# Tile 0's last embedding and final norm: spread over tile 1's attention and feed forward, or directly behind tile 0's own feed forward

## What was changed

Tile 0 goes through the phases `last` and `final_norm` directly behind its feed forward, as tile 1 does; everything of tile 0 that stood in tile 1's attention, `mixers_out` and feed forward is removed, with `last_turned`. Tile 0's three weight pieces (5 MB) stand in the stream right behind its feed forward's.

```diff
--- before.py
+++ after.py
@@ -243,8 +243,6 @@
             enter_cols(f"n_in{tt}", a["w_in_2"][0], [0, 512, 1024, 1304, 1816, 2328, 2600])
             for s in "kv":
                 enter(f"w1{tt}{s}", a[f"cmp_w1_{s}_2"][0].rearrange("(j p) n -> p j n", p=P))
-            if tt == 1:
-                enter_ple2(0)
             enter_cols(f"n_out{tt}", a["w_out_2"][0], [0, 512, 1024])
             for i in range(len(ffe) - 1):
                 enter(f"ffg{tt}{i}", cols(a["ffn_w_gate_2"][0], ffe[i], ffe[i + 1]))
@@ -252,8 +250,7 @@
             for cb in range(2):
                 for i, (k0, k1) in enumerate(((0, 8), (8, 16), (16, 22))):
                     enter(f"ffd{tt}{cb}{i}", cols(a["ffn_w_down_2"][0], cb * 512, cb * 512 + 512)[:, k0:k1, :])
-            if tt == 1:
-                enter_ple2(1)
+            enter_ple2(tt)
 
         enter_ple(1, "10")
         enter_tail(0)
@@ -1872,11 +1869,8 @@
                     if tt == 0:
                         phase(weigh, 6)
                     phase(ffn, (tt,), with_pool=by_pool(tt))
-                    if tt == 0:
-                        phase(last_turned, tt)
-                    else:
-                        phase(last, (tt,), with_pool=True)
-                        phase(final_norm, (tt,), with_pool=True)
+                    phase(last, (tt,), with_pool=by_pool(tt))
+                    phase(final_norm, (tt,), with_pool=by_pool(tt))
 
         def mixers_in(block, st, tt, QT, NG, kept):
             KS, VS, CT, CH, STB, QBD, AM, HID, KCMP, VCMP, CWT, POST, BIAS = (kept[k] for k in (
@@ -2317,62 +2311,6 @@
             FC = sb("NFC", [P, NH, 3], F32, st)
             MIXO = [sb(f"MIXO{i}", [P, 3, HD], F32, st) for i in range(2)]
             groups = [(1, 0, n, "s", 0, bias_at), (0, 2 * n, nc, "s", n, seen_at), (2, n, n, "w", 0, bias_at)]
-            PTT = sb("PTT0", [P, 2, P], F32, st)
-
-            def pe_last_gate(i):
-
-                if tt == 0 or i >= NH:
-                    return
-                cb, part = i // 4, i % 4
-                if part == 0:
-                    PE.wait_ge(*landed(f"ple2_gate0_{cb}"))
-                w = slot_of(f"ple2_gate0_{cb}")
-                for k in range(2 * part, 2 * part + 2):
-                    last = mul(XP[:, cb * 512:cb * 512 + 512], XT[:, k, 0:P], w[:, k, :], k == 0, k == KD - 1)
-                if part == 3:
-                    last.then_inc(*tick("last_gate"))
-                    released[place[f"ple2_gate0_{cb}"]] = now("last_gate")
-
-            def pe_last_input(i):
-
-                if tt == 0:
-                    return
-                if i == 0:
-                    b = job("pt0")
-                    if turn("pt0") > 1:
-                        PE.wait_ge(bank_free("pt0"), turn("pt0") - 1)
-                    for j in range(2):
-                        last = tr(b[:, j * P:(j + 1) * P], PIN[:, 2, 0, j * P:(j + 1) * P], ident)
-                    last.then_inc(bank_ready("pt0"), 1)
-                if i == 4:
-                    PE.wait_ge(*landed("ple2_proj0"))
-                    PE.wait_ge(bank_free("pt0"), turn("pt0"))
-                if i in (4, 6):
-                    half = i // 2 - 2
-                    w = slot_of("ple2_proj0")
-                    name = f"p{half}0"
-                    b = job(name)
-                    if turn(name) > 1:
-                        PE.wait_ge(bank_free(name), turn(name) - 1)
-                    for k in range(2):
-                        last = mul(b[:, :], PTT[:, k, :], w[:, k, half * 512:half * 512 + 512], k == 0, k == 1)
-                    last.then_inc(bank_ready(name), 1)
-                    if half == 1:
-                        weight_read("ple2_proj0", name)
-
-            def act_last_input(i):
-
-                if tt == 0:
-                    return
-                if i == 0:
-                    A.wait_ge(bank_ready("pt0"), turn("pt0"))
-                    copy(A, PTT[:, :, :], result("pt0")[:, 0:T].rearrange("p (k t) -> p k t", k=2)).then_inc(bank_free("pt0"), 1)
-                if i in (4, 6):
-                    half = i // 2 - 2
-                    name = f"p{half}0"
-                    A.wait_ge(bank_ready(name), turn(name))
-                    copy(A, Y[:, 0, half * 512:half * 512 + 512], result(name)[:, :]).then_inc(bank_free(name), 1)
-
             @block.tensor
             def _(pe):
                 for i in range(NH + 2):
@@ -2389,8 +2327,6 @@
                         if turn(f"w{h}") > 1:
                             PE.wait_ge(bank_free(f"w{h}"), turn(f"w{h}") - 1)
                         mul(b[:, 0:n], q, KS[r, 1, g, 0:n], True, True).then_inc(bank_ready(f"w{h}"), 1)
-                    pe_last_input(i)
-                    pe_last_gate(i)
                     if 1 <= i <= NH:
                         h = i - 1
                         pe.wait_ge(*nth("probs_ready", h + 1))
@@ -2445,7 +2381,6 @@
                         copy(A, PTC[h % 2][:, :], b[0:nc, T:T + P]).then_inc(bank_free(f"ts{h}"), 1)
                         if not by_pool(tt):
                             take_window(A, h)
-                    act_last_input(i)
 
             @block.vector
             def _(dve):
@@ -2514,11 +2449,6 @@
             @block.scalar
             def _(act):
                 take_turn(A, "yt", XT, xt_split(tt)[0])
-                if tt == 1:
-                    for cb in range(2):
-                        g = XP[:, cb * 512:cb * 512 + 512]
-                        A.wait_ge(S("last_gate"), cb + 1)
-                        A.activation(g, g, ACT.Sigmoid, scale=rms_cells(0)[0]).then_inc(*tick("last_gated"))
 
             @block.vector
             def _(dve):
@@ -2557,8 +2487,6 @@
                         weight_read(f"ff{s}{tiles[-1]}{e}", f"{s}{e}{tiles[-1]}")
                     if e > 0:
                         turn_step(e - 1)
-                    if e == 2 and tiles == (1,):
-                        pe_vector("fin", "fin0")
                 for cb in range(2):
                     bs = {}
                     for tt in tiles:
@@ -2605,31 +2533,7 @@
                         A.activation(SG[tt][e % 2][:, 0:wide[e]], result(f"g{e}{tt}")[:, 0:wide[e]], ACT.Silu, scale=rms_cells(tt)[0]).then_inc(bank_free(f"g{e}{tt}"), 1)
                     if e >= 1:
                         take_step(e - 1)
-                    if e == 2 and tiles == (1,):
-                        A.wait_ge(*nth("first_tile_sum", 1))
-                        act_rms("fin0", (0,), root=False)
                 take_step(steps - 1)
-
-            def close_first(e):
-
-                cells, _ = rms_cells(0)
-                if e == 1:
-                    V.wait_ge(S("last_gated"), 2)
-                    V.tensor_tensor(Y[:, 0, :], Y[:, 0, :], XP[:, :], ALU.mult).then_inc(*tick("dve_step"))
-                    V.wait_ge(*now("dve_step"))
-                    V.tensor_tensor(X[:, 0, :], X[:, 0, :], Y[:, 0, :], ALU.add).then_inc(*tick("first_tile_sum"))
-                    V.wait_ge(*now("first_tile_sum"))
-                if e == 3:
-                    V.wait_ge(*nth("fin0_sq", 1))
-                    V.tensor_scalar(cells, cells, 1.0 / D, EPS2, ALU.mult, ALU.add).then_inc(*tick("fin0_var"))
-                    V.wait_ge(*now("fin0_var"))
-                    V.wait_ge(*nth("fin0_rstd", 1))
-                    for i in range(2):
-                        s = slice(i * 512, (i + 1) * 512)
-                        V.scalar_tensor_tensor(Y[:, 0, s], X[:, 0, s], cells, dve_vector("fin0", i), ALU.mult, ALU.mult).then_inc(*tick("out_ready"))
-                    V.wait_ge(*now("out_ready"))
-                    for i in range(2):
-                        V.sem_inc(bank_free(f"fin0{i}"), 1)
 
             @block.vector
             def _(dve):
@@ -2643,24 +2547,11 @@
                         V.scalar_tensor_tensor(g, result(f"u{e}{tt}")[:, 0:wide[e]], rms_cells(tt)[0], g, ALU.mult, ALU.mult).then_inc(*tick("gated"))
                         V.wait_ge(*now("gated"))
                         V.sem_inc(bank_free(f"u{e}{tt}"), 1)
-                    if tiles == (1,):
-                        close_first(e)
                 for tt in tiles:
                     add_to_x((f"d0{tt}", f"d1{tt}"), tt, 14)
 
             pool_rms(block, "ffn", tiles)
-            if tiles == (1,):
-                block.gpsimd(lambda pool: pool_power("fin0_var", 1, "fin0_rstd", rms_cells(0)[0]))
-
-
-        def last_turned(block, st, tt):
-
-            @block.tensor
-            def _(pe):
-                pe_turn(PE, "xt", X, None, tiles=(tt,))
-
-            block.scalar(lambda act: act_rms_early("ple", "ple", tt))
-            block.vector(lambda dve: dve_rms_early("ple", "ple", tt))
+
 
         def last(block, st, tiles):
             pool_rms(block, "ple", tiles)
```

## The computation

```python
def second_block(x, p, ...):                      # one layer
    h = rms_norm_2(x, mix_norm_g[i])
    ...                                           # attention, convolution, gated linear attention
    x = x + jnp.concatenate([y_nsa, y_conv, y_gla], axis=-1) @ w_out[i]
    h = rms_norm_2(x, ffn_norm_g[i])
    x = x + (jax.nn.silu(h @ ffn_w_gate[i]) * (h @ ffn_w_up[i])) @ ffn_w_down[i]
    gate = jax.nn.sigmoid(rms_norm_2(x, ple_norm_g[i]) @ ple_w_gate[i])
    x = x + (p[i] @ ple_w_proj[i]) * gate         # the last embedding
    return rms_norm_2(x, final_norm_g)            # the final norm
```

## Baseline

| | before |
|---|---|
| median of 3 runs | 2221.89 us (2220.96 to 2223.92) |
| the profiled execution | 2225.2 us, span 2223.4 us |
| busy, share of the span | PE 68%, PEld 39%, DVE 65%, ACT 15%, POOL 44% |
| granted TensorE clock, mean | 0.805 |
| DMA | 761.67 MB, mean 343 GB/s |

### Its profile

One profiled execution on the slowest core, in us unless ns is written; L12 is line 12 of the kernel. 1 busy time (PEld: TensorE's weight loads), 2 busy tenths in 40 slices (PEclk: granted clock), 3 DMA queues, 4 the chain that ended last, 5 costly groups with the idle time before them and its releaser, 6 DMA issues. The chain is left out here.

```text
span 2223.4 us, 17110 instructions
## 1 busy us (share of the span) xinstructions
PE 1519.0 (68%) x5266; PEld 877.1 (39%) x5266; DVE 1453.3 (65%) x3161; ACT 325.8 (15%) x777; POOL 986.4 (44%) x1059
## 2 busy tenths in 40 slices
PE   8988600477655469766764987465666655889997
PEld 7447600233334145323533543263532232555453
DVE  1237899788788855888887578877887666243101
ACT  1220100111111111111111111111310000123101
POOL 0001477677755555766555577643455441000000
PEclk9989855789876689987666999677578877899998
DMA  7336999999999999999999999999899999663771
GB/s 264 77 121 227 399 409 409 392 409 409 389 403 396 404 404 384 408 398 393 396 406 405 393 406 409 389 399 390 295 363 401 399 399 398 226 233 114 254 275 57
DMA packets 268532, 761.67 MB, mean 343 GB/s; under 512 B 21310, under 2 KB 46605, under 8 KB 267802
## 3 DMA queue, kind: packets, MB, share of 16 engines
q0 software_dynamic: 147456, 536.94, 61.6%
q1 hardware_dynamic: 120986, 223.64, 28.2%
HBM read 757.88 MB, written 2.62 MB: 342 GB/s over the span
## 5 line engine op out<-in xcount | busy, mean ns | idle before, releaser
L924 POOL DMA_INDIRECT ROWS<-in_peer_u,IDX x512 | 482.9, 943 | 445.0 <-DVE ROWS L969 297.2
L969 DVE SCALAR_TENSOR_TENSOR ROWS<-ROWS,XP 128x1024 f32<-128x1024 f32 x512 | 606.8, 1215 | 53.1 <-DMA ROWS<-in_peer_u,IDX 45.6
L924 POOL DMA_INDIRECT ROWS<-in_peer_v,IDX x512 | 489.2, 955 | 307.4 <-DVE XP L973 112.2
L973 DVE SCALAR_TENSOR_TENSOR XP<-ROWS,GATE,XP 128x1024 f32<-128x1024 f32 x316 | 405.9, 1284 | 190.4 <-DMA ROWS<-in_peer_v,IDX 186.3
L288 PE MATMUL bank<-ring,XT 128*128 128x512 f32 (+6 forms) x928 | 405.2, 595 | 58.4 <-DMA ring<-in_ffn_w_up 31.4
L288 PE MATMUL bank<-ROWS,DG 128*128 128x512 f32 x774 | 370.9, 636 | 87.7 <-DMA ROWS<-in_peer_v,IDX 82.4
L288 PEld LDWEIGHTS bank<-ring,XT 128*128 128x128 f32 x928 | 190.4, 216 | 253.0 <-issue 184.6
L288 PEld LDWEIGHTS bank<-ROWS,DG 128*128 128x128 f32 x774 | 154.5, 205 | 297.0 <-issue 184.2
L288 PE MATMUL bank<-XT,ring 128*128 128x128 f32 (+2 forms) x1504 | 200.6, 298 | 38.1 <-DMA ring<-in_w_in 20.3
L288 PEld LDWEIGHTS bank<-XT,ring 128*128 128x128 f32 (+1 forms) x1504 | 193.3, 202 | 49.7 <-DMA ring<-in_w_in 21.3
L371 POOL TENSOR_TENSOR stat<-stat,CN 128x1 f32<-128x1 f32 x6 | 3.3, 548 | 338.7 <-DVE stat L1827 136.2
(11 more groups left out here) (385 smaller groups left out, 1487.8 us busy)
## 6 DMA issues: line engine op xcount, KB each, us to landing
ring<-in_peer_w_q SPq DMA_DIRECT2D x16, 2048.0 KB, 19.0
ring<-in_ple_w_gate SPq DMA_DIRECT2D x10, 2048.0 KB, 20.0
ring<-in_ffn_w_gate SPq DMA_DIRECT2D x8, 2048.0 KB, 15.5
ring<-in_ffn_w_up SPq DMA_DIRECT2D x7, 2048.0 KB, 19.5
ring<-in_a_w_in SPq DMA_DIRECT2D x6, 2048.0 KB, 10.3
ring<-in_w_in SPq DMA_DIRECT2D x6, 2048.0 KB, 27.2
ring<-in_ffn_w_down SPq DMA_DIRECT2D x6, 2048.0 KB, 30.2
ROWS<-in_peer_u,IDX POOLq DMA_INDIRECT x512, 12.6
```

Source lines behind the costliest of these rows:

```text
L924: G.indirect_dma_start(ROWBUF[slot(n, c)][:, :], None, tables[table], bass.IndirectOffsetOnAxis(IDX[:, tt, c:c + 1], axis=0)).then_inc(row ...
L969: V.scalar_tensor_tensor(row, row, 1.0, XP[:, :], ALU.mult, ALU.mult, accum_out=ACTV[:, tt, c:c + 1]).then_inc(row_used, 1)
L973: V.scalar_tensor_tensor(XP[:, :], row, gate, XP[:, :], ALU.mult, ALU.add).then_inc(row_used, 1)
```

## Timing with the edit

The kernel now needs 0.84% more time.

| | before | changed |
|---|---|---|
| median | 2221.42 us (2219.04 to 2227.22, 10 runs) | 2240.28 us (2236.46 to 2243.83, 9 runs) |
| ratio to before, 95% interval | | 1.0084 [1.0074, 1.0094] |
| the profiled execution | 2225.2 us, span 2223.4 us | 2238.73 us, span 2237.0 us |
| granted TensorE clock, mean | 0.805 | 0.796 |

What follows compares the result with a forecast made beforehand. It took pass 7 and tile 1's attention, bound by TensorE, to lie on the path that sets the end. 2221.9 + 24 added - 20 given back made about 2226; it predicted 2226.5 us, range 2220.5 to 2233.

Steps and rivals of the forecast that it cites:

- 20 us given back in tile 1's attention and feed forward: Matmuls, projection, norm-vector work and transposes leaving, gross 25 us, less 5 us for softmax waits and a later clock.
- The added work: In pass 7, tile 0's whole embedding and norm: 20.7 us on top, plus about 3 us through ScalarE, some 24 us.
- an estimate of 3 us for tile 0's way through ScalarE: Tile 0's roots on ScalarE with a table load, and X turned on ScalarE alone: about 3 us more.
- The gate weights: Tile 0's gate weights should land just in time, as their transfers compete with the last gathers; no size given.
- The norm vector in the feed forward: Leaves the feed forward: TensorE time 15.84 - 13.74 = 2.1 us saved.
- The attention: Tile 1's attention, TensorE busy 48.46 of 49 us: gate matmuls of 18.5 us and projection of 1.9 us leave.
- The 5 us taken off for a later clock and for waits on the softmax chain: Tile 1's attention without filler waits more, mainly in first heads, and its clock may rise later: 25 us becomes 20.
- The side case of a low clock: If the clock stays low in tile 1's attention, the whole kernel takes some 2235 us; no chance given.

## Review

### Why the prediction was wrong

The prediction was 2226.5 us (2220.5 to 2233), slower by 0.2%, as the balance of 24 us added behind tile 0's feed forward and 20 us given back in tile 1's attention and feed forward (2221.9 + 24 - 20 is 2225.9, which it put 0.6 us higher). The measured time is 2240.28 us, 18.9 us slower than before. The direction was right; the size was not, and one term is the reason. Filler means here the gate and projection matmuls of tile 0's embedding that stood between tile 1's attention heads; pass 7 is the last pass over tile 1's gathered rows.

**Main cause.** The embedding and norm of tile 0 add 21.9 us to the critical path ahead of the sum of pass 7, and the removal of the filler from tile 1's attention gives back only 1.0 us, because TensorE then runs all of the attention at 1.2 GHz, where before it ran at 2.4 from 12 us into it. The kernel before with just the filler left out took 2220.52 us, against 2220.64 us with it (ratio 0.9993 [0.9982, 1.0005]).

**The added work, forecast at 24 us: right.** From the last addition to tile 0's X to the start of pass 7's sum the trace shows 30.1 us instead of 8.2, 21.9 more. It was read from tile 1's own embedding and norm at the end of the kernel before, plus an estimate of 3 us for tile 0's way through ScalarE. That way cost 2.7 us more (turning X 2.19 instead of 1.15 us; from the embedding's addition to the end of the norm 1.7 us more). The forecast came out 2 us high because the embedding's matmuls took 17.42 us instead of the 19.06 of the row it was read from. The gate weights came in time: the first gate matmul follows 0.1 us behind the transposed X.

**The norm vector in the feed forward, forecast at 2.1 us: right.** That feed-forward step's TensorE time fell from 15.84 to 13.74 us, and the whole feed forward by 2.1 us.

**The attention, forecast to give back the rest of the 20 us, some 18: this step failed.** It gave back 1.0 us (49.3 to 48.3). The step took the 22 us of filler off a stretch in which TensorE was busy 48.46 of 49 us, priced the matmuls that stay as they were, and took off a few us for a clock that would rise later; that it might not rise at all was left out of the sum. Without the filler the granted clock was 0.50 through the whole attention, and the matmuls of a head took 5.91 us. They take 3.17 us at the upper level, as the run shows in which eight wasted 128x512 matmul records beside the first two heads of the changed kernel brought the clock up: attention 36.1 us instead of 48.3, whole kernel 2227.81 us (ratio to before 1.0031 [1.0019, 1.0043]). With wasted matmuls beside all eight heads the changed kernel took 2236.09 us: as in the kernel before, 32 records more on a TensorE with hardly a pause cost nothing that can be measured, since the clock they bring pays for them.

**The 5 us taken off for a later clock and for waits on the softmax chain: far too small, and the waits are the lesser part.** There is such a wait in the first heads, as forecast, but it is one of 1.20 us in the changed kernel, for ScalarE's exponentials. Behind it the heads follow one another on TensorE alone at the lower clock, and so they do at the upper one, 3.17 us each in the run with eight wasted records, where only the last head waits, 0.34 us.

**The side case of a low clock, forecast at 2235 us, is what came about.** It was named as a possibility and left out of the range. It was still priced 5 us too low: 2235 leaves some 11 us given back, and the attention and the feed forward gave back 3.1. By the marks of the two traces: +21.9 in pass 7, -1.0 in the attention, -2.1 in the feed forward, +1.4 in the mixers' output, where the lower clock lasts until about 2069 us, -1.7 in tile 1's last embedding and +0.7 between pass 7 and the attention sum to 19.2 us. The last embedding was quicker (TensorE 17.42 instead of 19.06 us) because of the clock too: in the kernel before, the granted clock was 0.50 from 2189 to 2192 us, at the start of its matmuls, and in the changed kernel it was 1.00 throughout. Why it fell there is open.

The Trainium skill, page "TensorE: Matmul & The Clock Gate", section "Part 1: The HAM clock gate (the "warmup" mystery)", has the clock gate pass half or all of the pulses, by how busy the array has been lately. The two levels agree with these traces, which show 0.50 and 1.00. That a busy engine alone brings the upper level does not, as far as the profile's busy time tells: from 2020 to 2056 us of the changed kernel's attention TensorE was busy 36.00 of 36.00 us at 0.50. The measurement decides here.

### What to carry to other kernels

Work that fills a stretch can be paid for by the clock it brings: before it is counted as a saving, look at the granted clock of the same kind of work where it stands without the filler, and price what stays at both levels. Here the removal and the move are two questions, and a run with the filler simply left out answers the first at once. Where a stretch on TensorE's path shows the lower clock while TensorE is busy, a few wasted wide matmuls at its head are a cheap trial: here eight records beside the first two heads gave back 12 us. The place matters: six such records in the wait just ahead of the attention gave back nothing that can be measured (2238.72 us).

### What the runs showed of the hardware that was not expected

- TensorE without a gap for 36 us stayed at the lower clock in the changed kernel's attention (36.00 of 36.00 us busy, granted 0.50). With four wasted 128x512 records beside each of the first two heads the clock rose some 12 us into the attention, and it stayed at 1.00 for the 24 us behind, over the same work that runs at 0.50 without them. What in those records raised it stays open.
- Carried into the attention at the upper level by six wasted records in the wait ahead, the clock fell after about 5 us and did not come back in the 41 us behind. Which of the two made it fall, a wait of 1.67 us or the attention's own matmuls, stays open.
